# Running dense stages of neighbouring blocks between the attention steps of a decoder layer

## The chip, the cores and the metric

One Trainium2 chip, 8 cores. Each core computes one of the 8 sequences of the batch with the same program and its own copy of all weights; the cores exchange nothing. The metric is the device time in microseconds of the slowest core. Smaller is better.

## The reference

For each sequence of 4096 positions and width 1024, one layer:

```
x = x + 0.5 * swiglu(rms_norm(x), w_gate, w_up, w_down)      # 1024 -> 2816 -> 1024
h = rms_norm(x);  p = h @ w_in                               # one projection, 2328 columns
z_a, q, k_c, v_c, k_s, v_s, k_w, v_w, g = split(p)
y_a = u * (tril(W_s) @ rms_norm(v) + b)                      # gelu(z_a) = (u, v), chunks of 128
y_b = g0 * compressed + g1 * selected + g2 * window          # 8 heads x 64, two kv groups
x = x + concat(y_a, y_b) @ w_out
x = x + 0.5 * swiglu(rms_norm(x), ...);  x = rms_norm(x)
```

`compressed` attends to an MLP summary of each run of 32 positions (stride 16); its probabilities, summed by 64-position blocks, rank those blocks. `selected` attends to the 16 best blocks (block 0 and the last two are forced in). `window` attends to the last 512 positions. All three add a relative-position bias and are softmaxes.

## The kernel before

The sequence is cut into 8 blocks of 512 positions (`NBLK`). One Python loop writes all instructions of block b, then of block b+1. `Prog.op` records every operation with the names that it reads and writes; `emit` then gives each engine its operations in the recorded order, with a semaphore wait where a named buffer was last touched by another engine. So each engine works strictly in program order, and a dependency is by name: all of `("KS", g)` or `"Vs"` is one name.

Activations are kept transposed, with the feature on the partitions (`xb` is the residual, float32; `hT` the normed bf16 copy). A block goes through these parts, named here for the rest of the text:

- **A**: load of `xb`; `norm_fm` (8 Squares on ACT, 8 matmuls with ones, Sqrt on ACT, a reciprocal and 8 products on DVE); `ffn("1")`: for each of 22 columns f, 8 gate matmuls, 8 up matmuls, Silu on ACT, a product on DVE ("gate/up"), then for each of 8 columns d, 22 matmuls and a residual add on DVE ("down"); again `norm_fm`; the projection (12 groups of 8 matmuls, ending on ACT in Gelu, or in Square, a matmul, Sqrt, and on DVE a reciprocal and products, or in a copy); the gMLP part (4 chunks, Gelu, Square, Sqrt, Sigmoid on ACT); the compression MLP (weights `w1r` streamed through 2 buffers) and its small tail.
- **B**: attention. For each of 4 query chunks c and 2 groups g, steps against 16 to 128 compressed keys, 128 window keys or 128 selected keys. A step in `Pipe.push` is one score matmul of 512 columns (plus one or two bias matmuls near the diagonal), an Exp on ACT, and 4 value matmuls of 65 columns (129 for compressed keys). `push` writes the score matmul of step n+1 and only then Exp and value matmuls of step n, so the pipe is one step deep.
- **C**: `wo` (8 groups of 8 matmuls), `norm_fm`, `ffn("2")`, the last `norm_fm`, and the store of `xb`.

PSUM has 7 banks of 512 float32 columns (`psb`) and one for transposes (`ps7`). Gate and up use two banks each in turn; scores two; the compressed result two, the window and selected results one each. SP issues nearly all DMAs, in program order. Weights are read as float32 and cast by POOL's queue at their first use and written back as bf16 (`scr_*`); later blocks read those.

Of the kernel before, what the change touches and what calls it, by code (L numbers as in the profile page):

```python
# [7 lines left out]
F32 = mybir.dt.float32  # L8
# [148 lines left out]
def _static_consts():  # L157
# [19 lines left out]
    c["c_selmask"] = m[:, :, 0, :].reshape(8, 4, 128, 64).transpose(0, 2, 1, 3).copy()  # L177
# [70 lines left out]
def build(shapes):  # L248
# [22 lines left out]
    yT = sb("yT", [128, 8, TB], BF16)  # L271
    QS = sb("QS", [128, 2, 4, 4, 128], BF16)
# [10 lines left out]
    VCF = sb("VCF", [128, 2, 2, 129], BF16)  # L283
    VCN = sb("VCN", [16, 2, 4, 129], BF16)
# [4 lines left out]
    gates = sb("gates", [128, 4, 24], F32)  # L289
    selm = sb("selm", [128, 4, 64], F32)  # L290
# [88 lines left out]
    for g in range(2):  # L379
        P.dma("pool", VCF[:, g, :, 64:129], dr["c_vcf_static"], writes=["VCF"])  # L380
# [8 lines left out]
    tril = sb("tril", [128, 128], F32)  # L389
    P.dma("sp", tril[:], dr["c_tril"], writes=["tril"])  # L390
    for hh in range(2):
        st = sb("wst32_%d" % hh, [128, 4, 128], F32)
        P.dma("sp", st[:], dr["wst"][:, 4 * hh:4 * hh + 4, :], writes=[("wst32", hh)])
        TT(WsT[:, 4 * hh:4 * hh + 4, :], st[:], tril[:, :].unsqueeze(1).to_broadcast([128, 4, 128]), ALU.mult,
           [("wst32", hh), "tril"], ["WsT"])
    P.dma("sp", rbx[0:32, :], dr["rbt"], writes=["rbx"])
    P.op("dve", lambda e: e.memset(rbx[32:33, :], 1.0), reads=[], writes=["rbx1"])
    P.dma("sp", ohs[:], dr["c_oh"], writes=["ohs"])
    for h in range(8):
        bk = psb[h % 2]  # L400
# [33 lines left out]
    def load_w1(kv, jq):  # L434
        i = ring("w1r", 2)
        sl = lambda a: a[kv, :, 8 * jq:8 * jq + 8, :]
        first = ("w1", (kv, jq)) not in seen
        wload(w1r[i][64:128, :, :], "w1", (kv, jq), sl, ("w1r", i), wt=False) if first else None
        wload(w1r[i][0:64, :, :], "w1", (kv, jq), sl, ("w1r", i))
        if not first:  # L440
            wload(w1r[i][64:128, :, :], "w1", (kv, jq), sl, ("w1r", i))
        return i

    for kv in range(2):
        for jq in range(4):
            i = load_w1(kv, jq)
            for jj in range(8):
                j = 8 * jq + jj
                MM(psb[6][:, 0:256], pesb[0:64, kv, j:j + 1].to_broadcast([64, 128]), w1r[i][0:64, jj, :],
                   j == 0, j == 31, [("w1r", i), "pesb"], [("ps", 6)])  # L450
        TT(hbias[:, kv, :], psb[6][:, 0:256], hbias[:, kv, :], ALU.add, [("ps", 6), ("hbias0", kv)], [("hbias", kv)])

    def norm_fm(gname, dst_is_h):
        for k in range(8):
            ACT(actT[:, k, :], xb[:, k, :], AF.Square, [("xb", k)], [("act", k)])
        for k in range(8):
            MM(psb[6][:, :], onesm[:, :], actT[:, k, :], k == 0, k == 7, [("act", k), "onesm"], [("ps", 6)])
# [37 lines left out]
    def rstd_bd(ps_ap, n, scale):  # L495
        pi = ring("PT", 6)
        ACT(PT[pi][:, 0:n], ps_ap, AF.Square, [ps_res[0]], [("PT", pi)])
        MM(psb[6][:, 0:n], bdm[:, :], PT[pi][:, 0:n], True, True, [("PT", pi), "bdm"], [("ps", 6)])
        fi = ring("Fr", 6)
        ACT(Fr[fi][:, 0:n], psb[6][:, 0:n], AF.Sqrt, [("ps", 6)], [("Fr", fi)], scale=scale, bias=EPS)  # L500
        DV("reciprocal", [("Fr", fi)], [("Fr", fi)], out=Fr[fi][:, 0:n], in_=Fr[fi][:, 0:n])
        return fi

    ps_res = [None]

    class Pipe:
# [4 lines left out]
        def push(self, lhsT, rhs, m, table, reads, pv):  # L511
            sp_ = self.n % 2
# [25 lines left out]
    for b in range(NBLK):  # L538
        t0 = b * TB
        tsl = slice(t0, t0 + TB)  # L540
        for k in range(8):
            P.dma("sp", xb[:, k, :], dr["xT"][128 * k:128 * k + 128, tsl], writes=[("xb", k)])
        P.dma("sp", selm[:], dr["c_selmask"][b], writes=["selm"])
        for g in range(2):
            P.dma("pool", VCN[:, g, :, 64:129], dr["c_vcn_static"][:, 4 * b:4 * b + 4, :], writes=["VCN"])
        norm_fm("ffn1_norm_g", True)
        ffn("1")
        if DEBUG and b == 0:
            dbg["x1"] = nc.dram_tensor("dbg_x1", [128, 8, TB], F32, kind="ExternalOutput").ap()
            P.dma("sp", dbg["x1"], xb[:], reads=[("xb", k) for k in range(8)], writes=["dbg_x1"])  # L550
        norm_fm("mix_norm_g", True)
        for j in range(12):
            iw = load_wA("wfm", j)
            pb_ = j % 2
# [3 lines left out]
            ps_res[0] = ("ps", pb_)  # L558
            if j < 4:
                ACT(uT[:, j, :], bank[:, :], AF.Gelu_apprx_tanh, [("ps", pb_)], [("uT", j)])  # L560
            elif j < 8:
                i = j - 4
                fi = rstd_bd(bank[:, :], TB, 1.0 / 64)
                for g in range(2):
                    rs = slice(64 * g, 64 * g + 64)
                    STT(QS[rs, g, :, i, :], bank[rs, :].rearrange("p (c q) -> p c q", c=4), qgc[rs, 0:1],
                        Fr[fi][rs, :].rearrange("p (c q) -> p c q", c=4), ALU.mult, ALU.mult,
                        [("ps", pb_), ("Fr", fi), "qgc"], [("QS", g)])
# [4 lines left out]
            elif j == 10:  # L573
                fi = rstd_bd(bank[:, :], TB, 1.0 / 64)
# [4 lines left out]
            else:  # L579
                fi = rstd_bd(bank[:, :], TB, 1.0 / 64)  # L580
                STT(KW[:, tsl], bank[:, :], kgc[:, 2:3], Fr[fi][:, :], ALU.mult, ALU.mult,
                    [("ps", pb_), ("Fr", fi), "kgc"], ["KW"])
        wtv = actT[:, 8:16, :].rearrange("p a t -> p (a t)").rearrange("p (k n) -> p k n", k=8)
        wtr = actT[:, 16:21, :].rearrange("p a t -> p (a t)")[:, 0:8 * 280].rearrange("p (k n) -> p k n", k=8)
        wload(wtv, "wtm_v", 0, lambda a: a, [("act", k) for k in range(8, 16)])
        wload(wtr, "wtm_r", 0, lambda a: a, [("act", k) for k in range(16, 21)])
        wtv_res = [("act", k) for k in range(8, 16)]
        wtr_res = [("act", k) for k in range(16, 21)]
        for ci in range(4):
            c = 4 * b + ci  # L590
# [13 lines left out]
            pi = ring("PT", 6)  # L604
            STT(PT[pi][:], Fr[fi][:], small[:, 2:3], gvrow[:], ALU.mult, ALU.mult, [("Fr", fi), "rsv2", "gvrow"], [("PT", pi)])
            for jj in range(4):
                for hh in range(2):
                    h = 2 * jj + hh
                    MM(psb[6][64 * hh:64 * hh + 64, 128 * jj:128 * jj + 128], PT[pi][:, 64 * h:64 * h + 64], WsT[:, h, :],
                       True, True, [("PT", pi), "WsT"], [("ps", 6)], skip_group_check=True)  # L610
            f3 = ring("Fr", 6)
            TT(Fr[f3][:], psb[6][:, :], bT[:].rearrange("p a t -> p (a t)"), ALU.add, [("ps", 6), "bT"], [("Fr", f3)])
            TT(yT[:, 0:4, qs], Fr[f3][:].rearrange("p (a t) -> p a t", a=4), uT[:, :, qs], ALU.mult,
               [("Fr", f3)] + [("uT", j) for j in range(4)], [("yT", ci)])
            P.op("act", lambda e, pr=pr, c=c: e.copy(out=Vs[:, :, c, 0:64], in_=psb[pr][:, 0:128].rearrange("p (g d) -> p g d", g=2)),
# [209 lines left out]
```

How the kernel before makes its waits and increments, by code:

```python
                def run(e_name, eng):  # L104
                    known = {}
                    def wait_all(pairs):
                        best = {}
                        for sem, val in pairs:
                            if best.get(sem.num, (None, 0))[1] < val:
                                best[sem.num] = (sem, val)
                        for key, (sem, val) in best.items():
                            if known.get(key, 0) >= val:
                                continue
                            known[key] = val
                            eng.wait_ge(sem, val)
                    for o in by_eng[e_name]:
                        pairs = [(ops[d]["sem"], ops[d]["val"]) for d in o["deps"]]
                        if o["dma"] and o["prev"] > 0:
                            pairs.append((o["sem"], o["prev"]))
                        wait_all(pairs)
                        ins = o["fn"](eng)
                        if o["marked"]:
                            ins.then_inc(o["sem"], 16 if o["dma"] else 1)
                    if e_name == final_wait_eng:
                        wait_all([(o["sem"], o["val"]) for o in all_dma])
```

## Time and profile before

| | us |
|---|---|
| median of 3 runs | 5494.35 (5483.33 to 5609.87) |
| profiled execution | 5509.36 |
| its span on the slowest core | 5507.8 (cores from 5474.2) |
| PE busy in the span | 4019.0 (73%) |
| ACT busy | 1711.4 (31%) |
| DVE busy | 1367.6 (25%) |
| mean granted TensorE clock | 0.810 of full speed |

Busy time is the union of an engine's instructions; the rest of the span it stood idle. The profile also gives, for any stretch, the busy time of each engine and the granted clock, the instructions in order of time, and for idle time the instruction that ended it. PE is TensorE's matmuls, ACT is ScalarE, DVE is VectorE, POOL is GpSimd, SP issues DMAs. Times are us unless marked ns.

### The profile page before, as it was taken

How to read it: one execution, taken by the hardware profiler on the slowest of the kernel's cores; microseconds unless marked ns; L12 is line 12 of the kernel's file. 1: busy time of each engine (PE TensorE's matmuls, PEld its weight loads, DVE VectorE, ACT ScalarE, POOL GpSimd, SP SyncE). 2: the span in 40 equal slices, each digit the busy share in tenths (PEclk: the TensorE clock that was granted, in tenths of full speed). 3: DMA queues.
4: the chain of work that ended last, by engine and by line, in shares of the span. 5: the costliest groups of instructions: out<-in, count | busy, mean ns of one | idle time of the engine just before them, and what ended most of it. 6: DMA issues, size and time to landing. Idle time of an engine off the chain costs nothing.

```text
span 5507.8 us, 63731 instructions; the slowest of 8 cores (5474.2 to 5507.8 us)
## 1 busy us (share of the span) xinstructions
PE 4019.0 (73%) x20592; PEld 1712.9 (31%) x20592; DVE 1367.6 (25%) x2749; ACT 1711.4 (31%) x2877; POOL 89.8 (2%) x173
## 2 busy tenths in 40 slices
PE   1665768578876779578876787767877678785778
PEld 0222323223322334233332333223333233332333
DVE  0132312322232222322231122311223112232112
ACT  0112201342133411353123521336212454114651
POOL 0110110000000000000000000000000000000000
PEclk9985789758886789678896798868888678896789
DMA  4891485203421144102431034210342102431004
GB/s 77 177 188 40 91 185 153 66 1 102 152 77 35 35 141 134 56 1 81 146 105 35 1 104 148 79 35 1 99 138 94 35 1 64 141 127 35 1 16 130
DMA packets 204731, 458.00 MB, mean 83 GB/s; under 512 B 27355, under 2 KB 31579, under 8 KB 203132
## 3 DMA queue, kind: packets, MB, share of 16 engines
q1 hardware_dynamic: 182124, 406.79, 23.6%
q0 software_dynamic: 22288, 47.13, 5.9%
q8 instruction: 178, 2.92, 0.2%
q14 instruction: 141, 1.16, 0.1%
HBM read 438.51 MB, written 62.44 MB: 91 GB/s over the span
## 4 chain that ended last, share of the span: by engine, by line
PE 58%; DMA 13%; ACT 12%; DVE 8%; issue 7%; SPq 1%; ACTq 0%; DVEq 0%; POOL 0%; POOLq 0%
PE psb L330 58%; ACT PT L336 8%; DVE Fr L339 4%; DMA w1r<-scr_w 3%; ACT L336 2%; DMA xb<-xT 1%; DMA wA<-wu 1%; DMA wD<-wd 1%; ACT Fr L336 1%; DMA scr_wu<-wA 1%; DMA wD<-scr_wd 1%; DVE xb L342 1%; ACT QS L748 1%; SPq L58 1%; DMA Fr<-fsc 1%
## 5 line engine op out<-in xcount | busy, mean ns | idle before, releaser
L330 PE MATMUL psb<-hT,wA 128*128 128x512 bf16 x6400 | 1532.6, 397 | 272.6 <-DVE hT L342 146.5
L336 ACT ACTIVATE PT<-psb 128x512 bf16<-128x512 f32 (+4 forms) x1556 | 899.5, 595 | 712.1 <-PE psb L330 689.7
L330 PEld LDWEIGHTS psb<-hT,wA 128*128 128x128 bf16 x6400 | 636.5, 100 | 1152.9 <-issue 484.7
L330 PE MATMUL psb<-actT,wD 128*128 128x512 bf16 x2816 | 629.7, 385 | 42.3 <-DMA wD<-wd 33.5
L336 ACT ACTIVATE Fr<-psb 128x512 f32<-128x512 f32 x464 | 277.1, 597 | 1041.9 <-PE psb L330 1041.0
L350 DVE TENSOR_TENSOR actT<-Fr,psb 128x512 bf16<-128x512 f32 x352 | 242.1, 688 | 1042.0 <-PE psb L330 1042.0
L330 PE MATMUL psb<-QS,KS 128*128 128x512 bf16 x1056 | 451.0, 427 | 52.5 <-ACT QS L748 52.5
L330 PE MATMUL psb<-Vs,PT 128*128 128x65 bf16 x4224 | 312.5, 198 | 206.6 <-ACT PT L336 189.3
L336 ACT ACTIVATE actT<-xb 128x512 bf16<-128x512 f32 x256 | 150.2, 623 | 987.1 <-PE psb L330 621.0
L336 ACT ACT_TABLE_LOAD x176 | 225.8, 1283 | 573.5 <-PE psb L330 434.9
L330 PEld LDWEIGHTS psb<-actT,wD 128*128 128x128 bf16 x2816 | 276.7, 99 | 393.5 <-issue 79.2
L330 PEld LDWEIGHTS psb<-Vs,PT 128*128 128x128 bf16 x4224 | 212.9, 99 | 527.0 <-issue 523.4
L339 DVE RECIPROCAL Fr<-Fr 128x512 f32<-128x512 f32 x80 | 268.2, 3353 | 383.2 <-ACT Fr L336 382.4
L339 DVE RECIPROCAL small<-psb 128x4 f32<-128x4 f32 x128 | 23.3, 182 | 953.9 <-PE psb L330 848.1
L342 DVE SCALAR_TENSOR_TENSOR xb<-psb,xb 128x512 f32<-128x512 f32 x128 | 88.6, 692 | 581.3 <-PE psb L330 581.3
L330 PE MATMUL psb<-w1r,csrc 64*32 64x256 bf16 (+1 forms) x1024 | 122.3, 413 | 142.2 <-DMA w1r<-scr_w 141.9
L330 PE MATMUL psb<-actT,onesm 128*128 128x512 bf16 x256 | 86.5, 430 | 179.9 <-ACT actT L336 177.8
L330 PE MATMUL psb<-QS,KW 64*128 64x512 bf16 x300 | 179.9, 600 | 0.0
L330 PE MATMUL psb<-Vw,PT 128*128 128x65 bf16 x1200 | 120.3, 241 | 44.7 <-ACT PT L336 42.0
L330 PEld LDWEIGHTS psb<-Vw,PT 128*128 128x128 bf16 x1200 | 93.3, 128 | 170.9 <-issue 170.9
L330 PEld LDWEIGHTS psb<-w1r,csrc 64*32 64x32 bf16 (+1 forms) x1024 | 92.6, 154 | 166.6 <-issue 160.6
L330 PE MATMUL psb<-actT,hT 128*128 128x280 bf16 (+1 forms) x512 | 136.3, 439 | 0.0
(124 smaller groups left out, 2265.7 us busy)
## 6 DMA issues: line engine op xcount, KB each, us to landing
wA<-scr_wg SPq DMA_DIRECT2D x308, 256.0 KB, 2.7
wA<-scr_wu SPq DMA_DIRECT2D x308, 256.0 KB, 2.7
wD<-scr_wd SPq DMA_DIRECT2D x112, 704.0 KB, 4.2
w1r<-scr_w SPq DMA_DIRECT2D x128, 256.0 KB, 3.7
wA<-scr_wfm SPq DMA_DIRECT2D x84, 256.0 KB, 4.2
xb<-xT SPq DMA_DIRECT2D x64, 256.0 KB, 7.8
outT<-xb SPq DMA_DIRECT2D x64, 256.0 KB, 3.5
wA<-scr_wo SPq DMA_DIRECT2D x56, 256.0 KB, 4.5
```

The costliest lines, as they stand in the source:

```text
L58: return e.dma_start(out=out, in_=in_, **kw)
L330: return P.op("pe", lambda e: e.matmul(out, lhsT=lhsT, rhs=rhs, start=start, stop=stop, **kw), reads, writes)
L336: return P.op("act", lambda e: e.activation(out=out, in_=in_, func=func, **kw), reads, writes)
L339: return P.op("dve", lambda e: getattr(e, name)(*a, **kw), reads, writes)
L342: return P.op("dve", lambda e: e.scalar_tensor_tensor(out=out, in0=in0, scalar=scalar, in1=in1, op0=op0, op1=op1), reads, writes)
L350: return P.op("dve", lambda e: e.tensor_tensor(out=out, in0=in0, in1=in1, op=op), reads, writes)
L748: P.op("act", lambda e, g=g, ci=ci, sr=sr: e.copy(out=QS[sr, g, ci, :, :], in_=ps7[sr, 256:384].unsqueeze(1).to_broadcast([64, 4, 128])), ...
```

## The change

The block loop becomes three Python generators, `stage_A(b)`, `stage_B(b)` and `stage_C(b)`, each of which yields after a small piece of work (half a column f, 8 of the 22 matmuls of a column d, one attention step, and so on: 81 yields in C, 109 in A). After A(0) alone, iteration b writes C(b-1) and then A(b+1), with steps of B(b) between their yields; C(7) comes alone at the end. `interleave` gives each dense yield n_a/n_d attention units, where n_d is set to 100 for C and 115 for A. To make room: gate and up have one PSUM bank each (`G_`, `U_`), a third (`D_`) takes what bank 6 took, scores keep two, the compressed result has one (126 columns per head: blocks 0, 62 and 63 are no longer ranked but always kept), window and selected share one. `yT`, `QS`, `VCN` and `gates` are doubled, `KW` and `Vw` become rings, `w1r` tiles are halved (16 loads of 4 rows instead of 8 of 8 rows), and the residual goes to memory after A and comes back for C (`x1scr`). `KS`, `Vs`, `kcT`, `VCF`, `hidT` and `xb` stay single.

```diff
-    w1r = [sb("w1r%d" % i, [128, 8, 256], BF16) for i in range(2)]
-    Fr = [sb("Fr%d" % i, [128, 512], F32) for i in range(6)]
+    w1r = [sb("w1r%d" % i, [128, 4, 256], BF16) for i in range(2)]
+    Fr = [sb("Fr%d" % i, [128, 512], F32) for i in range(5)]
...
     for kv in range(2):
-        for jq in range(4):
+        for jq in range(8):
             i = load_w1(kv, jq)
...
+    x1scr = nc.dram_tensor("x1scr", [2, 128, 8, TB], F32).ap()
+    G_, U_, D_ = 0, 1, 2
+    SB_ = (3, 4)
+    OC_, OWS_ = 5, 6
...
         DV("reciprocal", [("Fr", fi)], [("Fr", fi)], out=Fr[fi][:], in_=Fr[fi][:])
+        yield
         for k in range(8):
...
-            pg = f % 2
-            pu = 2 + f % 2
             for k in range(8):
-                MM(psb[pg][:, :], wA[ig][:, k, :], hT[:, k, :], k == 0, k == 7, ...)
+                MM(psb[G_][:, :], wA[ig][:, k, :], hT[:, k, :], k == 0, k == 7, ...)
+            yield
             for k in range(8):
-                MM(psb[pu][:, :], wA[iu][:, k, :], hT[:, k, :], k == 0, k == 7, ...)
+                MM(psb[U_][:, :], wA[iu][:, k, :], hT[:, k, :], k == 0, k == 7, ...)
             ACT(Fr[fi][:], psb[G_][:, :], AF.Silu, [("ps", G_)], [("Fr", fi)])
             TT(actT[:, f, :], Fr[fi][:], psb[U_][:, :], ALU.mult, ...)
+            yield
         for d in range(8):
...
             for f in range(NF):
                 MM(psb[po][:, :], wD[i][:, f, :], actT[:, f, :], f == 0, f == NF - 1, ...)
+                if f % 8 == 7:
+                    yield
             STT(xb[:, d, :], psb[po][:, :], 0.5, xb[:, d, :], ALU.mult, ALU.add, ...)
+            yield
...
+    def stage_A(b):
...
+        yield from norm_fm("mix_norm_g", True)
+        for k in range(8):
+            P.dma("sp", x1scr[bb, :, k, :], xb[:, k, :], reads=[("xb", k)], writes=[("x1scr", bb, k)])
         for j in range(12):
...
+            yield
...
+    def stage_B(b):
...
                     pipe.push(kcT[qr, col:col + m], rhs_q, m, table, ["kcT", QR], ...)
+                    yield
...
+    def stage_C(b):
+        for k in range(8):
+            P.dma("sp", xb[:, k, :], x1scr[bb, :, k, :], reads=[("x1scr", bb, k)], writes=[("xb", k)])
...
+    def interleave(dense, att, n_d, n_a):
+        acc = 0.0
+        ratio = n_a / max(n_d, 1)
+        d_alive = dense is not None
+        a_alive = att is not None
+        while d_alive or a_alive:
+            if d_alive:
+                try:
+                    next(dense)
+                except StopIteration:
+                    d_alive = False
+            if a_alive:
+                acc += ratio if d_alive else 1.0
+                while acc >= 1.0 and a_alive:
+                    acc -= 1.0
+                    try:
+                        next(att)
+                    except StopIteration:
+                        a_alive = False
+
+    for _ in stage_A(0):
+        pass
+    for b in range(NBLK):
+        parts = []
+        n_d = 0
+        if b >= 1:
+            parts.append(stage_C(b - 1))
+            n_d += 100
+        if b + 1 < NBLK:
+            parts.append(stage_A(b + 1))
+            n_d += 115
+        interleave(chain(*parts) if parts else None, stage_B(b), n_d, n_att_units(b))
+    for _ in stage_C(NBLK - 1):
+        pass
```

## Rows read from the trace of the kernel before

**Rows 1.** The page's head and its part on busy time.
```profile
span 5507.8 us, 63731 instructions; the slowest of 8 cores (5474.2 to 5507.8 us)
...
PE 4019.0 (73%) x20592; PEld 1712.9 (31%) x20592; DVE 1367.6 (25%) x2749; ACT 1711.4 (31%) x2877; POOL 89.8 (2%) x173
```

**Rows 2.** Stretches of block 4: us; busy PE, PEld, DVE, ACT, POOL; clock; DMA.
```profile
2699.60:2779.50 79.90, 79.39 (x352) 34.77 (x353) 18.88 (x28) 14.42 (x23) 0.00 (x0) 0.96 0.46 144
2779.50:2819.00 39.50, 38.42 (x179) 17.30 (x178) 5.53 (x8) 3.75 (x7) 0.00 (x0) 1.00 0.45 150
2819.00:2827.70 8.70, 1.81 (x9) 0.60 (x7) 5.07 (x4) 2.51 (x3) 0.00 (x0) 0.87 0.00 0
2827.70:2873.00 45.30, 30.55 (x102) 10.76 (x103) 25.68 (x20) 12.59 (x19) 0.00 (x0) 0.84 0.29 94
2873.00:2911.70 38.70, 21.17 (x97) 9.88 (x96) 14.78 (x19) 24.09 (x41) 0.00 (x0) 0.72 0.00 0
2911.70:2951.00 39.30, 15.68 (x139) 11.88 (x136) 3.19 (x8) 3.87 (x10) 0.00 (x0) 0.54 0.40 121
2951.00:2962.90 11.90, 3.55 (x29) 1.84 (x29) 3.17 (x14) 1.71 (x3) 0.00 (x0) 0.50 0.00 0
3189.10:3205.60 16.50, 16.43 (x65) 6.99 (x66) 4.84 (x7) 4.41 (x7) 0.00 (x0) 0.85 0.34 102
3205.60:3219.00 13.40, 5.97 (x16) 1.39 (x14) 9.43 (x10) 2.51 (x3) 0.00 (x0) 0.71 0.12 33
3337.30:3367.40 30.10, 4.67 (x8) 0.84 (x9) 12.79 (x12) 5.63 (x9) 0.00 (x0) 0.50 0.67 197
```

**Rows 3.** The same view: the attention stretch of each of the 8 blocks.
```profile
495.60:612.20 116.60, 81.24 (x358) 28.85 (x357) 45.25 (x185) 38.86 (x65) 0.00 (x0) 0.53 0.00 1
1106.80:1264.70 157.90, 123.51 (x653) 47.21 (x652) 45.62 (x185) 71.81 (x121) 1.01 (x2) 0.61 0.01 1
1701.80:1880.50 178.70, 136.95 (x813) 54.31 (x812) 45.63 (x185) 89.09 (x153) 1.01 (x2) 0.67 0.01 1
2321.90:2524.00 202.10, 155.54 (x974) 62.10 (x973) 45.63 (x185) 108.07 (x185) 1.01 (x2) 0.70 0.01 1
2962.90:3189.10 226.20, 172.98 (x1154) 70.00 (x1152) 45.63 (x185) 128.03 (x221) 1.01 (x2) 0.74 0.01 1
3633.20:3885.40 252.20, 191.58 (x1334) 77.59 (x1332) 45.64 (x185) 149.81 (x257) 1.01 (x2) 0.77 0.01 1
4330.10:4606.60 276.50, 208.40 (x1493) 86.25 (x1492) 45.63 (x185) 165.92 (x289) 1.01 (x2) 0.77 0.01 1
5048.60:5346.30 297.70, 226.26 (x1654) 93.51 (x1652) 45.63 (x185) 185.45 (x321) 0.00 (x0) 0.79 0.00 1
```

**Rows 4.** Groups of instructions on ACT: count | busy us, mean ns | idle before them.
```profile
L336 ACT ACTIVATE PT<-psb 128x512 bf16<-128x512 f32 x1434 | 832.4, 596 | 620.7 <-PE psb L330 598.9 <-ACT PT L336 0.7
...
L336 ACT ACT_TABLE_LOAD x176 | 225.8, 1283 | 573.5 <-PE psb L330 434.9 <-DVE hid L350 134.4
```

**Rows 5.** ACT in order of time, block 4: start, us, what [idle before, releaser].
```profile
2842.57 1.28 ACT L336 ACT_TABLE_LOAD   x1 [0.66 <-PE psb L330]
...
2877.58 0.19 ACT L336 ACTIVATION_READ_ACCUMULATOR Fr<-Fr 128x1 f32 x1
2877.84 1.28 ACT L336 ACT_TABLE_LOAD   x1
2879.13 0.20 ACT L336 ACTIVATE small<-small 128x1 f32<-128x1 f32 x1
```

**Rows 6.** PE in order of time, block 4: projection, then the attention's end of a group.
```profile
2860.40 3.17 PE L330 MATMUL psb<-hT,wA 128*128 128x512 bf16 x8 [2.49 <-DVE QS L342]
2865.43 3.61 PE L330 MATMUL psb<-hT,wA 128*128 128x512 bf16 x16 [1.86 <-DVE QS L342]
...
2989.61 0.28 PE L330 MATMUL psb<-Vs,PT 128*128 128x65 bf16 x4 [0.46 <-ACT PT L336]
```

**Rows 7.** DMA issues: count, KB each, median us from issue to landing.
```profile
w1r<-scr_w SPq DMA_DIRECT2D x128, 256.0 KB, 3.7
```

More of the change, by code:

```diff
@@ L444, in build @@
     for kv in range(2):
-        for jq in range(4):
+        for jq in range(8):
             i = load_w1(kv, jq)
-            for jj in range(8):
-                j = 8 * jq + jj
+            for jj in range(4):
+                j = 4 * jq + jj
                 MM(psb[6][:, 0:256], pesb[0:64, kv, j:j + 1].to_broadcast([64, 128]), w1r[i][0:64, jj, :],
@@ L608, in build @@
                     h = 2 * jj + hh
[L609 to L615, printed above, removed]
-                 [("ps", pr)], ["Vs"])
-            P.op("act", lambda e, pr=pr, c=c: e.copy(out=Vw[:, :, c % 8, 0:64], in_=psb[pr][:, 128:256].rearrange("p (g d) -> p g d", g=2)),
-                 [("ps", pr)], ["Vw"])
-            ACT(gates[:, ci, :], psb[pr][:, 256:280], AF.Sigmoid, [("ps", pr)], ["gates"])
+                    MM(psb[D_][64 * hh:64 * hh + 64, 128 * jj:128 * jj + 128], PT[pi][:, 64 * h:64 * h + 64], WsT[:, h, :],
+                       True, True, [("PT", pi), "WsT"], [("ps", D_)], skip_group_check=True)
+            f3 = ring("Fr", NFR)
+            TT(Fr[f3][:], psb[D_][:, :], bT[:].rearrange("p a t -> p (a t)"), ALU.add, [("ps", D_), "bT"], [("Fr", f3)])
+            TT(yT[:, bb, 0:4, qs], Fr[f3][:].rearrange("p (a t) -> p a t", a=4), uT[:, :, qs], ALU.mult,
+               [("Fr", f3)] + [("uT", j) for j in range(4)], [("yT", bb, ci)])
+            yield
         n0 = 32 * b - 1 if b > 0 else 0
@@ L624, in build @@
         for kv in range(2):
-            for jq in range(4):
+            for jq in range(8):
                 i = load_w1(kv, jq)
-                for jj in range(8):
-                    j = 8 * jq + jj
+                for jj in range(4):
+                    j = 4 * jq + jj
                     for g in range(2):
@@ L641, in build @@
                     [("ps", 7)], ["hidT"])
+            yield
         for kv in range(2):
@@ L746, in build @@
+                    yield
                 pipe.flush()
@@ L775, in build @@
                    [("ybb", 0), ("ybb", 1)], [("ps", 7)])
-            P.op("act", lambda e, ci=ci: e.copy(out=yT[:, 4:8, 128 * ci:128 * ci + 128],
+            P.op("act", lambda e, ci=ci: e.copy(out=yT[:, bb, 4:8, 128 * ci:128 * ci + 128],
                                                    in_=ps7[:, 512:1024].rearrange("p (a q) -> p a q", a=4)),
-                 [("ps", 7)], [("yT", ci)])
-        if DEBUG and b == 0:
-            dbg["yT"] = nc.dram_tensor("dbg_yT", [128, 8, TB], BF16, kind="ExternalOutput").ap()
-            P.dma("sp", dbg["yT"], yT[:], reads=[("yT", ci) for ci in range(4)], writes=["dbg_yT"])
+                 [("ps", 7)], [("yT", bb, ci)])
@@ new lines, in chain, with n_att_units @@
+    def chain(*gens):
+        for g_ in gens:
+            yield from g_
+    def n_att_units(b):
+        n = 0
+        for c in range(4 * b, 4 * b + 4):
+            nC = 1 + (1 if 8 * c - 8 > 0 else 0) + (1 if 8 * c - 8 > 128 else 0)
+            nW = min(5, c + 1)
+            n += 2 * (nC + nW + (c + 1) + 2) + 1
+        return n
+    def interleave(dense, att, n_d, n_a):
[17 more added lines that the diff above has]
+                        a_alive = False
```

289 lines of the change are left out of this document (155 added, 134 removed).

## The prediction

> **What bounds the kernel now.** I read the busy part first, then stretches of one middle block, then the attention stretch of every block, and last the order of instructions inside the stretches. PE is busy 73% of the span, ACT 31% [rows 1], so no engine is full on average; the stretches tell why. In gate/up and down PE is busy nearly all of 79.9 and 39.5 us at a clock of 0.96 and 1.00 [rows 2]: 16 x 22 and 8 x 22 matmuls of 512 columns, 0.224 us each at the down rate (39.5/176). These stretches are PE's. Projection, gMLP, compression, tail and the two norms around the feed-forwards are not: PE is busy 30.6 of 45.3, 21.2 of 38.7, 15.7 of 39.3, 3.6 of 11.9 us, and the change of block takes 30.1 us with 4.7 of PE [rows 2]. Attention runs at a clock of 0.53 to 0.79 [rows 3], with ACT's Exp of 0.60 us [rows 4] between score and value matmuls. Counting steps as the change does (72, 128, 160, 192, 228, 264, 296, 328 units in blocks 0 to 7), a unit costs 1.62, 1.23, 1.12, 1.05, 0.99, 0.96, 0.93, 0.91 us [rows 3]. From one attention to the next the dense part takes 444 us (3189.1 to 3633.2), in the first block 495, as its ffn2 weights are read for the first time [rows 3]. PE's own part of a unit is about 0.47 us at the upper clock: one score matmul 0.22, 11 bias matmuls in the 28 units of a group 0.09, four value matmuls about 0.16 (an estimate below the 0.28 that they show with their drain [rows 6]). So each unit leaves PE some half a microsecond that dense matmuls could use. That is the gain on offer: about 0.5 us x 1660 units, some 800 us, and part of the dense stalls.
>
 Whether Exp next to Silu or Gelu needs a load, no row shows, since they never meet before: 0 or 1 per change; I take 1, as each pair of those five that does meet pays it. Counting the functions in the new order I get about 900 loads instead of 177. In block 4's iteration all 44 Silus have an Exp on both sides: 88 loads there, some 133 in all.
> The load starts only after the awaited matmul [rows 5], and of 573.5 us of idle time before loads 434.9 ended with a matmul [rows 4]. So it can't hide in ACT's idle time, and it lies on a loop. PE's order is: gate(f), unit, up(f), unit, gate(f+1). The Silu of f is recorded before the Exp of the second unit, and that unit's value matmuls stand before gate(f+1). So: gate(f) ends, load 1.28, Silu 0.60 (the shape of the Exp), load 1.28, Exp 0.60, value matmuls 0.2, gate(f+1) 1.79, and hops between engines about 0.4 (an estimate): 6.1 us per column f, while PE's own work is 16 x 0.224 + 2 x 0.47 = 4.5. With only the unit between gate and up it is 4.1 (Silu and Exp hide behind up and gate), with none 3.6 as now. A second unit in the same place adds about 1.0 (first place) or 0.55 (second).
>
> **Part by part, iteration 4** (C(3), A(5), B(4)). The ratio is 228/215 = 1.06 units per yield; the real yields are 190, so 201 units are interleaved and 27 run alone afterwards. Before, each unit costs 0.99.
> - Gate/up, 44 columns, 93 units. Before 2 x 79.9 + 92 = 252. After 44 x 6.2 = 273, less 8 (9% of the units have no Exp), plus 7 for the slow first column after a norm: 272. +20.
> - Down, 16 columns, 51 units: no other function on ACT, and each Exp has 8 matmuls to hide behind. Before 79 + 50 = 129, after 79 + 51 x 0.47 + 3 = 106. -23.
> - `wo`, 16.5 us [rows 2] and 8.5 units: -4.
> - Norms and the change of block, 8.7, 13.4 and 30.1 us [rows 2]: 9 yields stand in them, 9.5 units that hide in the stall. PE still waits out the rest, since its next matmul in order needs the norm. -9.
> - Projection, 12.7 units: before 45.3 + 12.7 = 58. After, a Gelu group repeats the loop of 6.1 us; a group with a norm has matmuls 1.8, Square, a matmul, load, Sqrt, load, Exp, value matmuls: 7.4. 4 x 6.1 + 6 x 7.4 + 2 x 2.5 + 3 = 77 at the upper clock. PE idles near 4 us in each; the 8 matmuls after 2.49 us of idle time took 3.17 us (0.40 each, the 1.2 GHz level), the 16 after 1.86 us 3.61 (0.23, the 2.4 GHz level) [rows 6]. At the lower level throughout it is 95. I take 86, as the stretch runs at 0.84 now [rows 2]. +28, between +19 and +37.
> - gMLP, 12.7 units: Gelu, Sqrt, Sigmoid and now Exp, four loads in a chunk instead of three; 11.3 to 13 us a chunk against 9.7 now and 12.8 with its units: +1.
> - Compression, 10.6 units hidden in waits for `w1r`. The two loads of a tile carry one name, so the second waits for the first: 39.3/8 = 4.9 us per tile now, of which 3.7 is one landing [rows 7]. Halved tiles come 16 times, at 3.05 (half the landing) to 4.9 us: 49 to 78 us; I take 52, as the bytes halve. Before 39.3 + 10.5. +2, up to +28.
> - Waits by name: the new `KS` and `KW` columns of A are one name with those that B reads, so B's next score matmul queues behind Sqrt, reciprocal and products, and all of PE behind it: +8 (0 to 15).
> - The store and reload of the residual: on SP the `wfm` loads queue behind the stores, the last of which waits for the last column d; the norm's 8.7 us [rows 2] cover it, uncovered it is one landing, about 4 us. The reload is issued long before use. 0. One bank less for gate and up costs nothing without units: Silu and product (0.6 and 0.7 us) end within the next 8 matmuls. DVE's ranking chain, about 4 us a group, delays a product by less than the 6.1 us of a column. 0.
> - 27 units left alone: 0.
>
> Sum +23. By the same lines iteration 1 (0.60 units per yield: fewer loops) is +5, less 18 for first-use loads that are now covered: -13; 2, 3, 5, 6: +11, +16, +26, +27. Iteration 0 (A(1) and B(0)) has units of 1.62 us to save on and starts A(1) without waiting for a store: -28. Iteration 7 (C(6), 3.28 units per yield, 63 left alone): gate/up 9.4 us a column, so 0; down -18, `wo` -9, norms -10: about -39 with rounding. Start-up and A(0), where nothing covers the halved `w1r` tiles: +38 (0 to 90). In all 23 + 67 - 67 + 38 = +61. On the profiled execution's 5509.36 that is 5570; that execution lies 15 us over the median of 5494.35, so **5555 us**, about 1% slower. Two per cent is what a measurement can tell from no change here: 5384 to 5604 counts as the same.
>
> **A page's rule.** The largest gap that rows show around a load is 0.07 us (2877.77 to 2877.84), and the Sqrt follows at once [rows 5]. The Trainium skill, page "ScalarE: Activation LUTs", section "What ACT_TABLE_LOAD costs", gives a switch of set as 1283 ns and a further 1380 ns of drain; with that the loop would be 8.9 us and the sum would come out near 6290 us. The row's 1283 agrees, the drain does not appear here.
>
> **Rivals.** (1) *The clock falls inside gate/up* (slower). PE would idle 1.6 of 6.1 us there. At the lower level 8 matmuls take 3.17 us [rows 6]; PE's own work per column would be about 8.1 us, above the loop, so +1.9 for each of the some 266 columns that have a unit after up: 6060 if all of them, 5810 if half. For it: attention, with short stalls, runs at 0.74 [rows 3]. Against: 16 matmuls kept the upper level after 1.86 us of idle time [rows 6], and at the lower level PE would have no idle time left. It decides from about a quarter of these columns on, which is +125. Chance 0.2.
> (2) *The loads leave the loop* (faster). If Exp and Silu need no load between them, a column falls to PE's 4.5 us: 266 x 1.7 = 450 less, 5100. If a load is merely started ahead of the wait, 266 x 1.28 = 340 less, 5215. Nothing shows the first false; rows 5 and 4 speak against the second. Chance 0.15 together.
> (3) *Nothing overlaps*: the names serialize A and B anyway, units cost what they do now, and only extra loads and tiles remain: 5495 + 38 + some 20, the same within 2%. Chance 0.05; the doubled buffers speak against it.
> (4) *A standstill around each load*, measured in the rows at 0.07 us; if it grew to the length of a load, 266 x 2 x 1.28 = 680 more, 6240. Chance 0.02.
> The forecast has 0.58; its own range, from the projection's clock, the halved tiles and 0.3 us more or less per loop, is 5400 to 5720.
>
> **Chances.** Of the forecast 0.03 fall below 5384, 0.35 within 2%, 0.20 above. With the rivals: faster 0.23, same 0.40, slower 0.37. The range goes from 5270, leaving out most of (2), to 5880, leaving out the worse half of (1) and (4).
>
> **What will show it.** Right: about 900 table loads and some 2600 us of ACT; columns f of 6 us with Silu, load, Exp, load on ACT and 1.5 us of PE idle time before value matmuls, ended by ACT; down stretches of about 6.5 us a column with PE full; a projection of 80 to 95 us at a lower clock. Wrong: about 300 loads, or a load that starts before its matmul ends (2); matmuls of 0.4 us apart in gate/up (1); score matmuls waiting tens of us for DVE (3); compression tiles of 4.9 us would add 170 us in all. The forecast also fails if attention run alone after the dense work turns out much larger than 27 units.

## The result and the profile after

The changed kernel takes **5865.19 us** (median of 9 runs, 5753.14 to 6003.28) against 5493.9 of the kernel before (median of 10): the ratio is **1.0517, 95% interval 1.0468 to 1.0566**, 5% slower where 1% was forecast. In many runs the cores of one die were granted a lower clock than the rest and ended later; the ratio and all comparisons below leave those runs out. Of the four runs of the changed kernel that are left, three took 5753, 5758 and 5765 us and the profiled one 5822; the ratio counts all four. Below, the changed kernel stands at 5758 and the one before at 5494, so +264 where the sum had +61. Where a stretch of the changed kernel is shown, it is of core 5, which ended at 5750 us in the profiled execution.

The page of the changed kernel, head and busy time, against [rows 1]:

```profile
span 5820.7 us, 63857 instructions; the slowest of 8 cores (5750.3 to 5820.7 us)
...
PE 3995.9 (69%) x20592; PEld 1656.1 (28%) x20592; DVE 1335.0 (23%) x2623; ACT 2617.3 (45%) x3599; POOL 97.8 (2%) x189
```

PE does the same 20592 matmuls in a longer span. ACT has gained 900 us of work. The groups on ACT, columns as in [rows 4], say what work:

```profile
L335 ACT ACT_TABLE_LOAD x898 | 1152.1, 1283 | 926.8 <-PE psb L329 758.3 <-DVE hid L349 154.1 <-DVE m8b L338 0.8
L335 ACT ACTIVATE PT<-psb 128x512 bf16<-128x512 f32 (+3 forms) x1556 | 890.5, 595 | 1393.1 <-PE psb L329 1383.0
```

898 loads where there were 176, each still 1283 ns. In order of time on ACT, inside gate/up of iteration 4 (core 5):

```profile
3044.69 1.28 ACT L335 ACT_TABLE_LOAD   x1
3045.99 1.08 ACT L335 ACTIVATE PT<-psb 128x512 bf16<-128x512 f32 x2
3048.98 1.28 ACT L335 ACT_TABLE_LOAD   x1 [1.91 <-PE psb L329]
3050.28 0.60 ACT L335 ACTIVATE Fr<-psb 128x512 f32<-128x512 f32 x1
3050.89 1.28 ACT L335 ACT_TABLE_LOAD   x1
3052.19 1.08 ACT L335 ACTIVATE PT<-psb 128x512 bf16<-128x512 f32 x2
```

Load, Silu (`Fr`), load, two Exps (`PT`), and the first load starts only when the gate matmuls have ended. PE in the same stretch:

```profile
3046.96 1.89 PE L329 MATMUL psb<-hT,wA 128*128 128x512 bf16 x8
3048.68 0.38 PE L329 MATMUL psb<-QS,KS 128*128 128x512 bf16 x1
3048.90 0.29 PE L329 MATMUL psb<-Vs,PT 128*128 128x65 bf16 x4
3049.02 1.89 PE L329 MATMUL psb<-hT,wA 128*128 128x512 bf16 x8
3050.75 0.38 PE L329 MATMUL psb<-QS,KS 128*128 128x512 bf16 x1
3052.93 0.28 PE L329 MATMUL psb<-Vs,PT 128*128 128x65 bf16 x4 [1.80 <-ACT PT L335]
...
3058.97 0.28 PE L329 MATMUL psb<-Vs,PT 128*128 128x65 bf16 x4 [1.75 <-ACT PT L335]
```

The waiting value matmuls come at 3052.93 and 3058.97: a column takes 6.04 us and PE stands idle 1.8 of it, at the upper clock level (8 matmuls in 1.89 us; 0.94 and 0.98 of full speed over the two gate/up stretches below). All of iteration 4 on core 5, columns as in [rows 2]; in order `wo`, norm, gate/up, down, norms at the change of block, gate/up, down, norm, projection, gMLP, compression, tail with the units left alone:

```profile
2934.52:2959.90 25.38, 23.80 (x108) 8.73 (x108) 8.90 (x24) 5.63 (x10) 0.00 (x0) 0.83 0.28 79
2959.90:2970.34 10.44, 4.59 (x19) 1.47 (x19) 4.78 (x4) 7.63 (x12) 0.00 (x0) 1.00 0.03 11
2970.34:3113.37 143.03, 108.77 (x587) 45.13 (x587) 27.68 (x65) 94.12 (x111) 0.00 (x0) 0.94 0.27 81
3113.37:3163.37 50.00, 49.44 (x306) 22.84 (x305) 8.76 (x19) 15.05 (x27) 0.00 (x0) 1.00 0.27 88
3163.37:3200.43 37.06, 14.33 (x53) 4.21 (x52) 16.45 (x27) 17.65 (x26) 0.00 (x0) 0.57 0.45 156
3200.43:3337.61 137.18, 103.06 (x585) 44.03 (x584) 25.29 (x53) 94.70 (x112) 0.00 (x0) 0.98 0.27 84
3337.61:3389.13 51.52, 51.02 (x312) 23.13 (x311) 9.97 (x29) 15.24 (x27) 0.00 (x0) 1.00 0.38 121
3389.13:3399.68 10.55, 4.21 (x24) 1.47 (x21) 4.88 (x4) 7.56 (x12) 0.00 (x0) 0.87 0.59 175
3399.68:3491.06 91.38, 51.50 (x161) 16.58 (x162) 36.91 (x41) 37.47 (x45) 0.00 (x0) 0.63 0.13 41
3491.06:3544.50 53.44, 27.45 (x168) 13.26 (x165) 9.59 (x19) 36.05 (x58) 0.00 (x0) 0.72 0.00 1
3544.50:3610.97 66.47, 26.07 (x191) 14.06 (x189) 3.71 (x12) 12.13 (x21) 0.00 (x0) 0.53 0.30 91
3610.97:3652.24 41.27, 25.33 (x180) 10.92 (x180) 8.27 (x34) 20.08 (x34) 1.01 (x2) 0.67 0.12 36
```

The sum is 717.7. Before, the same work took 442.7 by [rows 2] (gate/up and down twice) and 226.2 in attention [rows 3], together 668.9: +49 where the sum had +23. Of all lines compression is furthest off: 66.5 against 52. Its transfers, from the page, against [rows 7]:

```profile
w1r<-scr_w SPq DMA_DIRECT2D x256, 128.0 KB, 2.8
```

Half the bytes take 2.8 us to land, not half of 3.7. What SP's queue waited for around a compression stretch (engine, line, waited for: us in total, times, longest), first in the kernel before, then in the changed one:

```profile
SPq L116 <- DMA w1r<-scr_w: 20.3, 6, 3.7
```

```profile
SPq L116 <- DMA w1r<-scr_w: 33.0, 14, 2.5
```

SP waits for its own transfers: the second half of a tile carries the name of the first and isn't issued before that has landed.

### The profile page after: what moved, and what is told of

It is laid out like the page before. It is cut to its first block, busy times and chain, and to the rows that moved or that the text cites. A ratio compares the mean times of both kernels' runs of the same rounds, so it can differ in the third digit from the quotient of the medians.

```text
span 5820.7 us, 63857 instructions; the slowest of 8 cores (5750.3 to 5820.7 us)
## 1 busy us (share of the span) xinstructions
PE 3995.9 (69%) x20592; PEld 1656.1 (28%) x20592; DVE 1335.0 (23%) x2623; ACT 2617.3 (45%) x3599; POOL 97.8 (2%) x189
## 4 chain that ended last, share of the span: by engine, by line
PE 48%; ACT 20%; issue 13%; DMA 12%; DVE 6%; SPq 1%; ACTq 0%; DVEq 0%; POOL 0%; POOLq 0%
PE psb L329 48%; ACT L335 8%; ACT PT L335 6%; DMA w1r<-scr_w 6%; ACT Fr L335 4%; DVE Fr L338 3%; DMA wD<-wd 1%; DMA w1r<-w 1%; DMA xb<-xT 1%; ACT actT L335 1%; DMA wA<-wu 1%; DVE xb L341 1%; DMA scr_wu<-wA 1%; SPq L58 1%; DMA Fr<-fsc 1%
## 5 line engine op out<-in xcount | busy, mean ns | idle before, releaser
L329 PE MATMUL psb<-hT,wA 128*128 128x512 bf16 x6400 | 1760.4, 423 | 120.5 <-DVE hT L341 50.7
L335 ACT ACT_TABLE_LOAD x898 | 1152.1, 1283 | 926.8 <-PE psb L329 758.3
L335 ACT ACTIVATE PT<-psb 128x512 bf16<-128x512 f32 (+3 forms) x1556 | 890.5, 595 | 1393.1 <-PE psb L329 1383.0
L329 PE MATMUL psb<-Vs,PT 128*128 128x65 bf16 x4224 | 326.5, 204 | 608.5 <-ACT PT L335 604.2
L329 PE MATMUL psb<-actT,wD 128*128 128x512 bf16 x2816 | 702.9, 399 | 28.6 <-DMA wD<-wd 27.5
L329 PEld LDWEIGHTS psb<-Vs,PT 128*128 128x128 bf16 x4224 | 249.5, 103 | 964.7 <-issue 906.1
L338 DVE RECIPROCAL Fr<-Fr 128x512 f32<-128x512 f32 x80 | 268.2, 3353 | 430.9 <-ACT Fr L335 430.4
L329 PE MATMUL psb<-Vw,PT 128*128 128x65 bf16 x1200 | 96.9, 209 | 147.8 <-ACT PT L335 146.9
L329 PE MATMUL psb<-actT,onesm 128*128 128x512 bf16 x256 | 99.8, 447 | 109.8 <-ACT actT L335 96.0
L329 PE MATMUL psb<-QS,KW 64*128 64x512 bf16 x300 | 135.8, 453 | 46.4 <-DVE KW L341 46.4
L329 PEld LDWEIGHTS psb<-w1r,csrc 64*32 64x32 bf16 (+1 forms) x1024 | 78.0, 151 | 308.6 <-issue 301.5
L329 PEld LDWEIGHTS psb<-Vw,PT 128*128 128x128 bf16 x1200 | 73.8, 107 | 244.4 <-issue 227.6
```

What stands on the lines that cost most here:

```text
L329: return P.op("pe", lambda e: e.matmul(out, lhsT=lhsT, rhs=rhs, start=start, stop=stop, **kw), reads, writes)
L335: return P.op("act", lambda e: e.activation(out=out, in_=in_, func=func, **kw), reads, writes)
L338: return P.op("dve", lambda e: getattr(e, name)(*a, **kw), reads, writes)
```

## The experiments

The theories: (1) the loads lie on the in-order loop, as forecast, and make up the loss; (2) the halved `w1r` tiles cost far more than forecast; (3) banks, names and the residual's round trip cost by themselves.

**Interleaving taken out** (`seq`).

```diff
-        interleave(chain(*parts) if parts else None, stage_B(b), n_d, n_att_units(b))
+        for st in (stage_A, stage_B, stage_C):
+            for _ in st(b):
+                pass
```

> The changed kernel with all its buffers, banks and tiles, but with the stages called one after the other for each block: no interleaving. Theory 1 (the cost is the interleaving of functions on ACT, plus the halved w1r tiles): the table loads fall back to about 180, the projection and gate/up to their old times, and what is left over the kernel before is the tiles alone. In the first block of the changed kernel, where nothing is interleaved, compression grew by 19 us and the prologue by 11; eight blocks make 8 x 19 + 11 = 163, so 5494 + 163 = 5657 (5620 to 5690). Theory 3 (single banks, the shared names and the residual's store and reload cost by themselves): 5750 or more. If the halved tiles cost nothing either: about 5500.

Measured: 5719 in both runs, 176 loads. That lies between the ranges given for theory 1 and theory 3. It is 225 over the kernel before, and the next run says that 197 of it are the tiles: theory 3 is left with some 28 us, which no run takes apart.

**The tiles alone** (`before_half`), in the kernel before.

```diff
-    w1r = [sb("w1r%d" % i, [128, 8, 256], BF16) for i in range(2)]
+    w1r = [sb("w1r%d" % i, [128, 4, 256], BF16) for i in range(2)]
-        sl = lambda a: a[kv, :, 8 * jq:8 * jq + 8, :]
+        sl = lambda a: a[kv, :, 4 * jq:4 * jq + 4, :]
```

> The kernel before with one part of the change alone: w1r tiles of 4 rows, sixteen pairs of transfers a block where there were eight. Theory 2 (the halved tiles cost a nearly fixed time per transfer): the 19 us of the first block in each of eight blocks, and 11 in the prologue: 5494 + 163 = 5657 (5630 to 5690), compression at 58 us a block. If bytes set the time, as the prediction's middle value took it: about 5500, compression at 40 to 42 us.

Measured: ratio 1.0358 (1.0314 to 1.0403), +197 us; compression 59 to 61 us in every block. Theory 2 holds, at the top of its range (5689 and 5691 us).

**The tiles put back** (`after_w8`): the same lines the other way round, in the changed kernel.

> The changed kernel with 8-row w1r tiles put back, in the prologue and in compression; everything else stays interleaved. Theory 2: start-up and first block give back 11 + 19 us, the seven interleaved compressions 14.5 each: 5865 - 30 - 100 = 5735 (5700 to 5770). Rival, that the interleaved compressions are long because of the attention units and their loads, not because of the tiles: only the 30 us, about 5835.

Measured: ratio 1.0149 (1.0119 to 1.0179), three runs of 5570 to 5583. (The expectation started from 5865; against 5758 it says 5628, and the runs gave some 186 off instead of 130.) The `w1r` matmuls of the prologue and the first compression gave back 26 and 18 us, and iteration 4's compression fell from 66.5 to 45.8.

**A name for each half of a tile** (`after_names`), the tiles still halved.

```diff
-            wload(w1r[i][64:128, :, :], "w1", (kv, jq), sl, ("w1r", i))
+            wload(w1r[i][64:128, :, :], "w1", (kv, jq), sl, ("w1r", i, 1))
-                           [("csrc", kv), ("w1r", i)], [("ps", (G_, U_)[g])])
+                           [("csrc", kv), ("w1r", i, g)], [("ps", (G_, U_)[g])])
```

> The changed kernel, with its 4-row w1r tiles, but each half of the partitions of a tile under a name of its own, so that neither the second transfer nor the first half's matmuls wait for the other half. Theory 2a (the tiles cost so much because the one name puts two fixed landings of 2.8 us one behind the other on SP): compression falls from 66 to some 40 us a block or less, and the time by about 190: 5758 - 190 = 5570 (5530 to 5610). Theory 2b (a fixed cost per transfer in the queue or in the DMA engines, whatever the names): less than 60 off, 5700 or more.

Measured: ratio 1.019 (1.0158 to 1.0222), 5595 and 5597: 162 off, with the same 256 transfers, which now land in 3.1 us. Iteration 4's compression falls to 50.2 us, not to the expected 40. SP's waits for a landing in the same stretch:

```profile
SPq L116 <- DMA w1r<-scr_w: 0.6, 2, 0.5
```

So the one name does put a landing in front of each second issue. But it does so with whole tiles too, so it is not the whole cost of halving. Compression of iteration 4 on core 5, with halved tiles and two names (this run), whole tiles and one name (after_w8), whole tiles and two names (best_a2, below):

```profile
3421.25:3471.47 50.22, 28.97 (x190) 15.13 (x188) 3.72 (x12) 12.16 (x21) 0.00 (x0) 0.53 0.45 121
3415.24:3461.04 45.80, 23.63 (x190) 14.28 (x188) 3.71 (x12) 12.16 (x21) 0.00 (x0) 0.57 0.43 121
3080.31:3119.30 38.99, 22.27 (x190) 13.59 (x188) 3.71 (x12) 12.10 (x21) 0.00 (x0) 0.68 0.52 142
```

Halving costs 21 us under one name (66.5 against 45.8) and 11 under two (50.2 against 39.0): about half of its cost is the name. The rest, as I read it, goes with the landings, of which there are twice as many: 3.1 us for half the bytes here, 4.7 for a whole tile in best_a2.

**No units inside compression** (`after_nocmp`).

```diff
-                if jq % 2 == 1:
-                    yield
```

> The changed kernel without the yields inside the compression loop; the 8 to 10 units that stood there run alone at the end of the iteration. Theory: units lengthen an interleaved compression, because their matmuls and waits stand ahead of those that free a tile. Then compression falls from 66 to some 59 us, as in the first block, and the units cost about what they cost alone, so the time stays: 5758 (5730 to 5790). Rival: the units were hidden in the waits, and the 8 us come from other traffic or from the way the tiles are read: compression stays near 66, and 7 x 9 us are added, 5820 (5800 to 5840).

Measured: ratio 1.0524 (1.0455 to 1.0593), four runs of 5783 to 5814. That is some 35 above the changed kernel, but the kernel before took 5493 to 5535 beside it, so the 35 is not clear of the noise. The time lies between the two forecasts. Compression took 61, 61, 65, 61, 66, 64 and 66 us in the seven interleaved blocks (core 3), against 70, 64, 67, 67, 66, 65 and 66 in the changed kernel (core 5): it fell to 61 in three and stayed in four. The first and last of the 128 `w1r` matmuls of iteration 4's stretch, by tile, in the changed kernel (core 5) and then without units (core 3; columns: duration in ns, lowest, median and highest; first and last start):

```profile
L329 PE MATMUL psb<-w1r,csrc x128: 394/417/428, 3544.5 to 3603.7; 64*32 64x256 bf16 x128
```

```profile
L329 PE MATMUL psb<-w1r,csrc x128: 394/414/428, 3521.4 to 3580.1; 64*32 64x256 bf16 x128
```

59.2 us with units and 58.7 without: the units were hidden in the waits, as the prediction had it, and taking them out made the tail longer (41 to 50 us in iteration 4). What compression has beyond the tiles stands at the two turns behind its two groups of `w1r` matmuls, where the Gelu of the hidden layer has an Exp on either side. From the start of the last matmul before a turn to the first behind it, the changed kernel takes 7.4 and 7.3 us in iteration 4, and 4.1 and 3.4 in the first block, which runs without units. In the three blocks of 61 us the first turn takes 4.1 to 4.2. In the others an Exp still stands next to the Gelu without units inside, as here in iteration 4 (core 3):

```profile
3548.14 1.28 ACT L335 ACT_TABLE_LOAD   x1 [27.99 <-DVE hid L349]
...
3551.61 1.28 ACT L335 ACT_TABLE_LOAD   x1
3552.90 0.60 ACT L335 ACTIVATE PT<-psb 128x512 bf16<-128x512 f32 x1
```

**Exp in place of Silu** (`after_exp`): `AF.Silu` becomes `AF.Exp`, so the kernel leaves Silu out and its result is another.

> The changed kernel with Exp in place of Silu in both feed-forwards, which changes that part of the computation: the same instructions of the same sizes, but no change of function between gate/up and attention. Theory 1: some 600 of the 900 table loads go; a column with a unit after up falls from 6.0 us to PE's own 4.5, 266 x 1.5 = 400 us less: 5465 (5420 to 5520). Rival (the clock falls or the units' own waits take the loads' place): a column stays above 5.5 us, and the time above 5700.

Measured: 5345 in one run. From 5758 that is 413 less (the expectation had 400), as theory 1 had it. 323 loads are left. The two gate/up stretches of iteration 4 (core 7):

```profile
2761.20:2869.14 107.94, 104.31 (x586) 45.66 (x587) 26.67 (x60) 37.29 (x66) 0.00 (x0) 0.94 0.36 107
2956.39:3058.64 102.25, 100.30 (x586) 45.39 (x584) 24.43 (x52) 37.77 (x67) 0.00 (x0) 0.97 0.38 113
```

PE is nearly full, and the 70 us that gate/up took over the 210 here went with the loads.

**Silu by way of Tanh, with whole tiles** (`w8_tanh`): silu(x) is x/2 (1 + tanh(x/2)). Tanh shares a table set with Exp by the Trainium skill, page "ScalarE: Activation LUTs", section "Table sets".

```diff
-            ACT(Fr[fi][:], psb[G_][:, :], AF.Silu, [("ps", G_)], [("Fr", fi)])
+            ACT(Fr[fi][:], psb[G_][:, :], AF.Tanh, [("ps", G_)], [("Fr", fi)], scale=0.5)
+            STT(Fr[fi][:], Fr[fi][:], 1.0, psb[G_][:, :], ALU.add, ALU.mult, [("Fr", fi), ("ps", G_)], [("Fr", fi)])
```

> The changed kernel with 8-row tiles, and silu(x) computed as x/2 (1 + tanh(x/2)): Tanh on ACT, one more product on DVE, 0.25 in place of 0.5 at the residual. The Trainium skill, page ScalarE: Activation LUTs, section Table sets, lists tanh in the set of exp. Without that sentence: if Tanh next to Exp needs no load, gate/up falls as with Exp in place of Silu, by some 410 us (5758 to 5344 there, from undisturbed runs), and DVE's extra 0.7 us hides behind the next matmuls: 5572 - 410 = 5160 (5120 to 5220). If Tanh needs loads as Silu does: 5570 to 5600. If the extra DVE product delays the gate bank: up to 0.7 us x 300 columns more, 5370.

Measured: ratio 0.9489 (0.9419 to 0.9559), 5186 and 5237. 323 loads, as with Exp: that row of the Trainium skill holds here. One of the two runs lies above the expected range.

**Tiles, names, Tanh for Silu and Sigmoid** (`best_a`), and the same run again (`best_a2`).

> The changed kernel with 8-row tiles, a name for each half of a tile, Tanh in place of Silu and in place of Sigmoid. Sum: 5160 for tiles and Tanh; the split names let compression run at 25 to 35 us instead of 46, 7 x 15 = 105 less, start-up and first block 15 + 15 less; 32 Sigmoids without two loads each, perhaps 1.3 us each on the path, 40 less: 4985 (4900 to 5080). If the split names bring nothing more with 8-row tiles: 5120.

> The changed kernel with 8-row tiles, a name for each half of a tile, Tanh in place of Silu and Sigmoid, run once more for an interval, and as the base of the three runs beside it. Its undisturbed run took 5043: 5043 (5020 to 5070), a ratio of 0.918 to before.

Measured: 5043 in one run, then 5042 to 5051 in four, ratio **0.9201 (0.9183 to 0.9219)**. Split names do help 8-row tiles as well: iteration 4's compression takes 39.0 us instead of 45.8 (core 5, best_a2 and after_w8).

**The same edits without interleaving** (`before_nt`).

> The kernel before, not interleaved, with the same edits: a name for each half of the w1r tile, Tanh in place of Silu and Sigmoid. It shows what the edits bring without the interleaving. Compression from 39.5 to some 25 us, 8 x 15 = 120 less, start-up 15 less, one load a chunk of gMLP less at most (32 x 1.3 = 40): 5494 - 150 = 5340 (5290 to 5420). If the names matter only where tiles are halved: 5460.

Measured: ratio 0.9752 (0.9704 to 0.98), 5338 to 5371. So some 136 of the gain belong to names and functions. The interleaving itself, with the Silu and Sigmoid loads and the one name out, brings 5338 to 5371 down to 5042 to 5051, some 300 us.

**No loads at all** (`no_loads`): `AF.Sqrt` and `AF.Gelu_apprx_tanh` become `AF.Tanh` in best_a, so the kernel leaves out both functions and its result is another.

> The same kernel with Tanh in place of Sqrt and Gelu too, which changes that part of the computation: the same instructions, and no change of table set left anywhere. It bounds what the remaining 291 loads cost in norms, projection, gMLP and compression. If each of them lies on PE's path, as in gate/up: 291 x 1.28 = 373 less, 4670 (4640 to 4720). If half of them hide behind units and reciprocals: 4860. If they were all hidden: 5040.

Measured: ratio 0.8537 (0.8471 to 0.8603), 4664 to 4707: 339 to 382 off 5046, 1.17 to 1.31 us for each of 291 loads. So on average next to nothing of a load is hidden. This is the whole effect of taking them out: the mean granted clock went from 0.855 to 0.887 too. Projection, gMLP and compression of iteration 4 (core 5):

```profile
2751.11:2813.91 62.80, 40.71 (x161) 13.80 (x162) 36.89 (x41) 16.07 (x29) 0.00 (x0) 0.80 0.22 68
2813.91:2842.28 28.37, 21.37 (x169) 11.20 (x166) 9.63 (x23) 14.72 (x41) 0.00 (x0) 0.91 0.00 1
2842.28:2874.39 32.11, 21.14 (x191) 13.47 (x188) 4.01 (x12) 8.21 (x18) 0.00 (x0) 0.72 0.62 173
```

**The true ratio of units to steps** (`best_b`).

```diff
-            n_d += 100
+            n_d += 81
-            n_d += 115
+            n_d += 109
```

> The base with the true numbers of steps of the dense stages in the ratio of units to steps (81 and 109 in place of 100 and 115). It tests the prediction's last term, that the units left alone after the dense work cost what they cost before and no more. Some 27 units an iteration and 63 in the last (225 in all) move beside dense work; there they take PE's own 0.47 us in place of 0.9 to 1.0: 225 x 0.5 = 110 less, 4935 (4900 to 4980). If a unit beside dense work costs as much as alone: 5043.

Measured: ratio 0.9305 (0.9278 to 0.9332), 5102 and 5105, 57 us slower than best_a2. Expectation missed. Gate/up, down and the rest of iteration 7 (core 2), first in best_a2, then in best_b:

```profile
4508.17:4696.98 188.81, 157.06 (x1086) 71.51 (x1085) 53.48 (x132) 89.50 (x164) 0.00 (x0) 1.00 0.20 62
4696.98:4792.96 95.98, 81.10 (x573) 36.35 (x571) 16.11 (x51) 43.30 (x78) 0.00 (x0) 0.98 0.13 46
4792.96:4860.31 67.35, 45.97 (x374) 19.40 (x374) 15.43 (x35) 47.17 (x82) 0.00 (x0) 0.87 0.29 87
```

```profile
4541.08:4770.80 229.72, 186.54 (x1255) 82.16 (x1254) 56.82 (x151) 108.39 (x197) 0.00 (x0) 0.95 0.16 51
4770.80:4884.95 114.15, 91.51 (x669) 41.32 (x666) 16.43 (x52) 53.04 (x97) 0.00 (x0) 0.97 0.11 39
4884.95:4910.85 25.90, 11.20 (x72) 4.23 (x72) 9.94 (x13) 14.28 (x23) 0.00 (x0) 0.68 0.56 195
```

Moving units out of the last stretch saves 41 us there and costs 41 and 18 in gate/up and down: with 4.05 units in a step instead of 3.28 the later ones have, as I read it, no dense matmuls left to hide behind. On this core iteration 7 as a whole grew by 28 us and iterations 2 to 6 by 45 together, while start-up and iteration 0 together took 22 less.

**Norms by exp(-0.5 ln x)** (`best_c`, on best_b), **and with the old ratio** (`best_d`).

```diff
-        ACT(Fr[fi][:], psb[D_][:, :], AF.Sqrt, [("ps", D_)], [("Fr", fi)], scale=1.0 / D, bias=EPS)
-        DV("reciprocal", [("Fr", fi)], [("Fr", fi)], out=Fr[fi][:], in_=Fr[fi][:])
+        ACT(Fr[fi][:], psb[D_][:, :], AF.Ln, [("ps", D_)], [("Fr", fi)], scale=1.0 / D, bias=EPS)
+        ACT(Fr[fi][:], Fr[fi][:], AF.Exp, [("Fr", fi)], [("Fr", fi)], scale=-0.5)
```

> best_b with exp(-0.5 ln(x)) on ACT in place of Sqrt and the reciprocal on DVE, in the norms and in the projection's norms. The reciprocal of 128x512 takes 3.35 us, 80 of them. If Ln costs a load where Sqrt did: 32 norms x (3.35 - 0.60) = 88 less, and 48 in the projection x about 1.5 (two banks hide a part) = 70 less: 4935 - 160 = 4775 (4730 to 4850). If Ln and the Exp behind it need a load each where Sqrt needed one: 80 x 1.28 = 100 of that is lost, 4880. If a set with both Ln and Exp is taken and Tanh then costs loads against Exp in gate/up: 5200 or more.

> best_c with the ratio of units to steps as recorded (100 and 115). best_b was 57 us slower than best_a2 for the true numbers, best_c 204 faster than best_b: if both hold together, 5046 - 204 = 4842 (4810 to 4875). If the cheaper norms change what the units beside them cost, about 4900.

Measured: best_c 0.8933 (0.8907 to 0.8959), 4875 to 4904, some 205 less than best_b where 160 were expected. Loads fall from 319 to 220, so a norm by Ln and Exp needs fewer than one by Sqrt, and the 80 reciprocals of this row of best_a2's page are gone (how the 205 us divide between the two is not tested):

```profile
L338 DVE RECIPROCAL Fr<-Fr 128x512 f32<-128x512 f32 x80 | 268.2, 3353 | 432.8 <-ACT Fr L335 432.4
```

best_d: 4840 and 4848, as expected, the fastest of those that compute the reference, 12% under the kernel before (two runs, no interval).

## Why the prediction was wrong, step by step

- *What the interleaving does to ACT*: right. "About 900" loads were 898, 2600 us of ACT 2617, the loop of 6.1 us 6.04, PE's idle time of 1.6 us 1.8. That the loads lie on the path is shown by after_exp (-413) and no_loads (-339 to -382).
- *Gate/up* 280 against 272 and *down* 101.5 against 106: right within 3 and 4%. *Projection* 91 (86), *gMLP* 53 (52), *`wo`* 25.4 (21), norms 58 (53): each a little short. The 8 us for waits by name have no place of their own in the rows; that they and *down* covered a part of what the others were short is luck. Clock and waits of these stages were not tested one by one.
- ***Compression*, the step that failed.** "I take 52, as the bytes halve": it took 66.5, and 64 to 70 in each of the seven interleaved blocks. That is about 100 of the 184 us by which core 5 (5505 us before, 5750 after) lies beyond the sum of +61. The mechanism stood in the same line (one name, one landing behind the other), and so did bounds of 49 and 78; the value was taken from the wrong end. A tile comes every 3.7 us where 3.25 was assumed, as half the bytes take 2.8 us to land. That the tiles cost this is shown by before_half (197) and after_w8 (186); after_names gives 162 back by the names, which help whole tiles too. And the Gelu at each turn, which the sum gave no loads, adds about 7: the two turns take 14.7 us where they take 7.5 without units beside them. With the loads out (no_loads) they take 10.4. That the units hide in the waits was right (after_nocmp).
- *Start-up and A(0)*: +38 forecast, +47 on core 5, where the first compression ended at 532 us instead of 485 (`w1r` matmuls of the prologue 114 us against 89, compression 59 against 40).
- *Iterations 0 and 1*: -28 and -13 forecast, together some +8 on core 5. Compression has 30 of these 49 us; where the other 19 are is open, as the prediction has no lines of its own for them.
- *Iteration 7*: -39 forecast, about -18 on core 5. Gate/up took 229 where 9.4 us a column make 206: units beyond the second in one place cost more than the 1.0 that I gave them. Some 20 more us.
- Iterations 2 to 6 came out 11 to 26 us over their forecasts, of which 13 to 15 each are compression; the rest is spread over the lines above. *Units left alone*: their cost was right (27 units and the tail 41 us, 39 by the sum), and best_b shows that they are no loss.
- The chances do not add up: the 0.03 of the forecast and the 0.15 of rival (2) make 0.18 for faster, not 0.23, and 0.42 for slower, not 0.37.
- The rivals: (1) is out, the gate/up stretches ran at 0.94 to 0.98. (2) is out: the loads are there (898) and start behind their matmul. (3) is out, as down with its units took 101.5 us where the two took 129 one after the other. (4) is out at 1.17 to 1.31 us a load in no_loads. The drain that the Trainium skill (page "ScalarE: Activation LUTs", section "What ACT_TABLE_LOAD costs") adds to a load would make it 2.66; these runs do not show it.

## What to carry to other kernels

Before interleaving two streams on an engine that works in order, list the functions that will meet on ACT. In these kernels a change of table set cost about its whole load on the path, and Tanh in place of Silu, which needs no load next to Exp, was worth as much (333 to 397 us, w8_tanh against after_w8) as the interleaving itself (some 300). When a buffer is halved to make room, price the transfer by its landing and not by its bytes (128 KB took 2.8 us where 256 KB took 3.7), and see whether a shared name puts one landing behind the other. Where a bound of a term is 26 us away and the term comes seven times, settle it from the row before summing. Test a change with each by-product taken out alone: here whole tiles, a name for each half and Tanh for Silu and Sigmoid turned a loss of 5% into a gain of 8%.

## What was not expected of the hardware

A reciprocal of 128x512 on DVE takes 3353 ns (the row above), about five times the 688 ns of a product of that size by the page of the kernel before. There the reciprocals of the norms make 4% of the chain of work that ended last.
